# DRAM to DRAM copies written with the chunk, not the partition, as their outermost dimension

## The chip, the cores and the metric

The kernel runs on one core of one Trainium2 chip. The metric is the device time of one execution in microseconds (us); lower is better.

## The reference

Two transformer-like blocks in a row over 512 tokens of width 1024, all in float32. What matters here is the feed-forward part, which comes four times (two layers of the first block, and twice in the second), and what stands around it:

```python
# first block, each of two layers
x = layer_norm(DN_ALPHA * x + mix, ln_mix_g[i], ln_mix_b[i])       # mix: conformer_conv, then attention @ b_wo
g = causal_dwconv(x @ w_gate, conv_w, conv_b)
ffn = (silu(g) * (x @ w_up)) @ w_down                              # w_down: 2816 x 1024
ple = sigmoid(x @ ple_w_gate) * (p @ ple_w_proj)
x = layer_norm(DN_ALPHA * x + ffn + ple, ...)
# second block
x = x + 0.5 * rms_norm(swiglu(rms_norm(x), ff1_gate, ff1_up, ff1_down))
x = x + rms_norm(hybrid_mixer(rms_norm(x)))                        # w_in, attentions, w_out
x = x + 0.5 * rms_norm(swiglu(rms_norm(x), ff2_gate, ff2_up, ff2_down))
```

## The kernel before

All weights lie in one DRAM array `ws` of chunks, each 128 partitions x 1024 floats (512 KB), in the order in which they are used: pw1, pw2, ple0, gateup0, down0, qkv, wo, ple1, gateup1, down1, gateup2, down2, hybrid, wout, gateup3, down3. `CHUNK[name]` is the first chunk of a part.

A chunk goes through a fixed line. SP loads it into one of four slots of `raw` (line 604; `load` waits until the chunk four before it is done, `chunk_done >= c - 3`). ACT writes its high part to `wH` (`high`, line 1849), DVE or POOL the low part to `wL` (POOL's `split`, line 690), and TensorE multiplies three products per tile (high by high, high by low, low by high; lines 953 to 955 and 986 to 988). Each engine works in the order of its program, and waits on semaphores. ACT and DVE also do the norms, the attention's element-wise work and the evictions in that same order, and SP's loads wait in order too.

The four down products (instances 0 to 3) are computed in a scheme of seven products for eight, and need sums of quarters of neighbouring weight chunks. These sums are made in DRAM by accumulating DMAs that POOL issues (`first_sum` to `fourth_sum`, lines 753 to 782), into the DRAM arrays `firsts` (44 pieces of 128 x 512), `sums` (44 pieces of 128 x 1024) and `thirds`. Before any sum of an instance, its bases are copied there from `ws`, by 12 copies that POOL issues in `copy_base(inst, n)`:

- n = 0 to 5, pair copies into `sums`: two chunks each, but the last has one (`PAIR_COPIES`, NP = 11). Source: every second chunk of `ws`.
- n = 6 to 8, half copies into `firsts`: the right halves of 4, 4 and 3 chunks (`HALF_COPIES`).
- n = 9 to 11, copies into `thirds`, of the same size.

`bases_there(inst)` (a wait of POOL for all 12) stands ahead of the instance's first sum. POOL issues the copies long before the sums: for instance 0 one after each `split` from chunk 20 on (the last chunks of pw2, and ple0); for instance 1 during qkv, right before the sums, which then take one `split` each; for instance 2 right after those sums, during the last attention heads, wo and ple1; for instance 3 one with each rope of the hybrid stage, where the chunks' low parts are on DVE (line 3352):

```python
for i in ROPES:
    if ROPES.index(i) < COPIES:
        copy_base(3, ROPES.index(i))
    ...
    pool.tensor_tensor(low, whole, fp(high), ALU.subtract).then_inc(rope_low, 1)
```

The DMAs of SP run on queue q1, those of ACT on q10, those of POOL on q0, all on the core's same 16 DMA engines.

Of the kernel before, what the change touches and what calls it, by code (L numbers as in the profile page):

```python
# [13 lines left out]
S = 512  # L14
D = 1024
# [182 lines left out]
def build_block(nc, ws, xT, xN, pT, params, consts, rope, w1, rows, out):  # L198
    with ExitStack() as ctx:
# [3 lines left out]
        def sem(name):  # L203
            return ctx.enter_context(nc.semaphore(name))
# [158 lines left out]
        bases_copied = sem("bases_copied")  # L363
# [199 lines left out]
        firsts = nc.dram_tensor("firsts", (4 * NP, P, S), F32).ap()  # L563
        sums = nc.dram_tensor("sums", (4 * NP, P, D), F32).ap()
# [121 lines left out]
        def _(pool):  # L686
# [42 lines left out]
            def copy_base(inst, n):  # L729

                d0, p0, k = CHUNK[f"down{inst}"], NP * inst, n - len(PAIR_COPIES)
                if k < 0:
                    a, b = PAIR_COPIES[n]
                    pool.dma_start(sums[p0 + a:p0 + b].rearrange("k p n -> p k n"),
                                   ws[d0 + 2 * a + 1:d0 + 2 * b:2].rearrange("k p n -> p k n")).then_inc(bases_copied, 16)
                elif k < len(HALF_COPIES):
                    a, b = HALF_COPIES[k]
                    pool.dma_start(firsts[p0 + a:p0 + b].rearrange("k p n -> p k n"),
                                   ws[d0 + 2 * a:d0 + 2 * b:2, :, S:D].rearrange("k p n -> p k n"))\
                        .then_inc(bases_copied, 16)  # L740
                else:
                    a, b = HALF_COPIES[k - len(HALF_COPIES)]
                    pool.dma_start(thirds[inst, :, a * S:b * S].rearrange("p (k n) -> p k n", n=S),
                                   ws[d0 + 2 * a:d0 + 2 * b:2, :, S:D].rearrange("k p n -> p k n"))\
                        .then_inc(bases_copied, 16)
# [168 lines left out]
            for inst in range(3):  # L914
                if inst < 2:
                    for n in range(COPIES):
                        split(begun // SLOTS, begun % SLOTS)
                        copy_base(inst, n)
                        begun += 1
                if inst == 1:  # L920
                    for n in range(NP + 2):
                        split(begun // SLOTS, begun % SLOTS)
                        sums_of_step(1, n)
                        begun += 1
                    for n in range(COPIES):
                        split(begun // SLOTS, begun % SLOTS)
                        copy_base(2, n)
                        begun += 1
                splits(begun, CHUNK[f"gateup{inst}"] + 2 * SEVEN_FROM[inst] + (2 if PAIRED[inst] == 1 else 0))
                plain_splits(inst)  # L930
                down_parts(inst)
                begun = CHUNK[f"down{inst}"] + DOWN
            splits(begun, lo)
# [3 lines that stand above are left out]
                whole, high, low = rope_parts(i)  # L937
                pool.wait_ge(rope_high, ROPES.index(i) + 1)
                pool.tensor_tensor(low, whole, fp(high), ALU.subtract).then_inc(rope_low, 1)
# [2729 lines left out]
```

## Time and profile before

| | us |
|---|---|
| median of 3 runs | 2263.4 (2263.01 to 2266.91) |
| the profiled execution | 2263.4, its span 2261.8 |
| TensorE busy | 2195.7 (97%), granted clock 0.997 |
| DVE / ACT / POOL busy | 1644.0 / 1199.5 / 720.7 |
| DMA, software queue q0 | 92.29 MB, 19.3% of the 16 engines |
| DMA, SP's queue q1 | 242.91 MB, 32.0% |

The span is the time from the first to the last instruction of the core. Start times below are counted from its start. An engine's idle time before an instruction is put down to what released it. A DMA row tells the time from its issue to its landing.

### The profile page before, as it was taken

How to read it: one execution, taken by the hardware profiler on the slowest of the kernel's cores; microseconds unless marked ns; L12 is line 12 of the kernel's file. 1: busy time of each engine (PE TensorE's matmuls, PEld its weight loads, DVE VectorE, ACT ScalarE, POOL GpSimd, SP SyncE). 2: the span in 40 equal slices, each digit the busy share in tenths (PEclk: the TensorE clock that was granted, in tenths of full speed). 3: DMA queues.
4: the chain of work that ended last, by engine and by line, in shares of the span. 5: the costliest groups of instructions: out<-in, count | busy, mean ns of one | idle time of the engine just before them, and what ended most of it. 6: DMA issues, size and time to landing. Idle time of an engine off the chain costs nothing.

```text
span 2261.8 us, 37043 instructions
## 1 busy us (share of the span) xinstructions
PE 2195.7 (97%) x13094; PEld 1886.0 (83%) x13094; DVE 1644.0 (73%) x2447; ACT 1199.5 (53%) x2126; POOL 720.7 (32%) x482
## 2 busy tenths in 40 slices
PE   8999999999999999999999999999899999999998
PEld 6767898888888787899987899988778768899986
DVE  6966656678744345766698888888658972899898
ACT  6665444456655545443465644456645674444475
POOL 6944444321236535322102322221112343311101
PEclk9999999999999999999999999999999999999999
DMA  6636465675458864332264256695354593223364
GB/s 207 197 117 246 147 154 140 152 209 192 159 198 170 193 237 139 118 102 97 98 214 163 75 139 145 144 244 189 136 190 150 123 148 93 101 96 110 102 223 144
DMA packets 117497, 350.75 MB, mean 155 GB/s; under 512 B 12496, under 2 KB 12496, under 8 KB 117328
## 3 DMA queue, kind: packets, MB, share of 16 engines
q1 hardware_dynamic: 76320, 242.91, 32.0%
q0 software_dynamic: 36928, 92.29, 19.3%
q10 hardware_dynamic: 4144, 14.16, 1.9%
q8 instruction: 65, 1.06, 0.2%
q14 instruction: 40, 0.33, 0.0%
HBM read 338.76 MB, written 94.37 MB: 191 GB/s over the span
## 4 chain that ended last, share of the span: by engine, by line
PE 75%; DVE 10%; ACT 6%; DMA 5%; issue 2%; POOL 1%; DVEq 0%; SPq 0%; ACTq 0%; POOLq 0%
PE banks L953 9%; PE banks L955 8%; PE banks L954 8%; PE banks L1162 5%; PE banks L1164 5%; PE banks L1163 5%; PE banks L1251 4%; PE banks L1253 4%; PE banks L1252 4%; DMA raw<-ws 4%; PE banks L1296 3%; PE banks L1298 3%; PE banks L1297 3%; PE banks L986 2%; PE banks L988 2%
## 5 line engine op out<-in xcount | busy, mean ns | idle before, releaser
L1849 ACT ACTIVATE wH<-raw 128x1024 fp32r<-128x1024 f32 x363 | 380.9, 1052 | 419.3 <-DMA raw<-ws 138.5
L690 POOL TENSOR_TENSOR wL<-raw,wH 128x1024 fp32r<-128x1024 f32 x110 | 282.4, 2572 | 447.5 <-ACT wH L1849 444.0
L953 PE MATMUL banks<-xH,wH 128*128 128x512 f32 (+1 forms) x1080 | 413.4, 383 | 11.4 <-DVE xL L2587 7.4
L954 PE MATMUL banks<-xL,wH 128*128 128x512 f32 (+1 forms) x1080 | 407.8, 378 | 0.0
L955 PE MATMUL banks<-xH,wL 128*128 128x512 f32 (+1 forms) x1080 | 407.7, 377 | 0.0
L953 PEld LDWEIGHTS banks<-xH,wH 128*128 128x128 f32 x1080 | 203.7, 189 | 57.0 <-DVE wL L2592 8.5
L955 PEld LDWEIGHTS banks<-xH,wL 128*128 128x128 f32 x1080 | 203.6, 188 | 38.0
L954 PEld LDWEIGHTS banks<-xL,wH 128*128 128x128 f32 x1080 | 203.9, 189 | 35.4
L853 POOL TENSOR_TENSOR wL<-raw,wH 128x1024 fp32r<-128x1024 f32 x36 | 100.6, 2796 | 187.0 <-ACT wH L1849 187.0
L1162 PE MATMUL banks<-wH,mixXH 128*128 128x512 f32 x312 | 122.8, 393 | 12.0 <-DVE mixXL L2996 7.0
L1163 PE MATMUL banks<-wH,mixXL 128*128 128x512 f32 x312 | 121.5, 389 | 0.0
L1164 PE MATMUL banks<-wL,mixXH 128*128 128x512 f32 x312 | 121.5, 389 | 0.0
L1162 PE MATMUL banks<-xL,mixXH 128*128 128x512 f32 x304 | 118.4, 390 | 2.6 <-DVE mixXL L3000 2.6
L1163 PE MATMUL banks<-xL,mixXL 128*128 128x512 f32 x304 | 118.3, 389 | 0.0
L1164 PE MATMUL banks<-xH,mixXH 128*128 128x512 f32 x304 | 118.3, 389 | 0.0
L897 POOL TENSOR_TENSOR tmp<-tmp 128x1024 f32<-128x1024 f32 x12 | 34.7, 2902 | 258.3 <-ACT tmp L2162 258.3
L2963 DVE TENSOR_TENSOR wL<-raw,wH 128x1024 fp32r<-128x1024 f32 x80 | 98.9, 1236 | 9.1 <-ACT wH L1849 9.0
L2963 DVE TENSOR_TENSOR xH<-raw,xL 128x1024 fp32r<-128x1024 f32 x76 | 92.5, 1217 | 7.6 <-ACT xL L1849 7.6
L2857 DVE TENSOR_TENSOR wL<-raw,wH 128x1024 fp32r<-128x1024 f32 x72 | 87.8, 1219 | 5.8 <-ACT wH L1849 1.7
L1251 PE MATMUL banks<-mixXH,wH 128*128 128x256 f32 x288 | 82.8, 287 | 5.9 <-DVE hW L3079 5.7
L763 POOL DMA_DIRECT2D sums<-firsts x44 | 38.4, 872 | 145.7 <-DMA raw<-ws 102.4
L1849 ACT ACTIVATE xL<-raw 128x1024 fp32r<-128x1024 f32 x76 | 78.2, 1049 | 7.6 <-DMA raw<-firsts 4.5
(416 smaller groups left out, 6230.4 us busy)
## 6 DMA issues: line engine op xcount, KB each, us to landing
raw<-ws SPq DMA_DIRECT2D x327, 512.0 KB, 3.3
raw<-sums SPq DMA_DIRECT2D x44, 512.0 KB, 4.2
sums<-ws POOLq DMA_DIRECT2D x20, 1024.0 KB, 6.4
firsts<-ws POOLq DMA_DIRECT2D x44, 256.0 KB, 5.0
sums<-firsts POOLq DMA_DIRECT2D x44, 256.0 KB, 5.8
thirds<-ws POOLq DMA_DIRECT2D x44, 256.0 KB, 6.3
sums<-sums POOLq DMA_DIRECT2D x44, 256.0 KB, 5.7
raw<-ws SPq DMA_DIRECT2D x44, 256.0 KB, 3.3
```

The costliest lines, as they stand in the source:

```text
L690: pool.tensor_tensor(wL[:, j, :], raw[:, j, :], fp(wH[:, j, :]), ALU.subtract).then_inc(low_ready, 1)
L853: pool.tensor_tensor(wL[:, i % SLOTS, :], raw[:, i % SLOTS, :], fp(wH[:, i % SLOTS, :]), ALU.subtract)\
L953: pe.matmul(bank, wH[:, slot, cols], rh, start=start, stop=False)
L954: pe.matmul(bank, wH[:, slot, cols], rl, start=False, stop=False)
L955: return pe.matmul(bank, wL[:, slot, cols], rh, start=False, stop=stop)
L1162: pe.matmul(ps[bank], high, w_high, start=start, stop=False, skip_group_check=True)
L1163: pe.matmul(ps[bank], low, w_high, start=False, stop=False, skip_group_check=True)
L1164: return pe.matmul(ps[bank], high, w_low, start=False, stop=False, skip_group_check=True)
L1251: pe.matmul(out, w_h[:, m], x_h[:, k, :], start=start and k == 0, stop=False, skip_group_check=True)
L1252: pe.matmul(out, w_h[:, m], x_l[:, k, :], start=False, stop=False, skip_group_check=True)
L1849: act.activation(high_slot(c)[:, 0:w], raw_slot(c)[:, 0:w], ACT.Copy).then_inc(high_ready, 1)
L2963: dve.tensor_tensor(low_slot_of(c)[:, 0:w], raw_slot(c)[:, 0:w], fp(high_slot(c)[:, 0:w]), ALU.subtract)\
```

## The change

In `copy_base` the pair copies and the half copies lose their rearrangement on both sides. Before, both access patterns are (partition, chunk, columns); now they are (chunk, partition, columns), as the arrays lie in DRAM. The same bytes go to the same places, by the same number of DMAs, at the same places of POOL's program, with the same semaphore. The copies into `thirds` stay as they are.

```diff
                 if k < 0:
                     a, b = PAIR_COPIES[n]
-                    pool.dma_start(sums[p0 + a:p0 + b].rearrange("k p n -> p k n"),
-                                   ws[d0 + 2 * a + 1:d0 + 2 * b:2].rearrange("k p n -> p k n")).then_inc(bases_copied, 16)
+                    pool.dma_start(sums[p0 + a:p0 + b], ws[d0 + 2 * a + 1:d0 + 2 * b:2]).then_inc(bases_copied, 16)
                 elif k < len(HALF_COPIES):
                     a, b = HALF_COPIES[k]
-                    pool.dma_start(firsts[p0 + a:p0 + b].rearrange("k p n -> p k n"),
-                                   ws[d0 + 2 * a:d0 + 2 * b:2, :, S:D].rearrange("k p n -> p k n"))\
-                        .then_inc(bases_copied, 16)
+                    pool.dma_start(firsts[p0 + a:p0 + b], ws[d0 + 2 * a:d0 + 2 * b:2, :, S:D]).then_inc(bases_copied, 16)
```

## Rows read from the trace of the kernel before

**Rows 1.** The page: busy us, share of the span and instructions of each engine.

```profile
PE 2195.7 (97%) x13094; PEld 1886.0 (83%) x13094; DVE 1644.0 (73%) x2447; ACT 1199.5 (53%) x2126; POOL 720.7 (32%) x482
```

**Rows 2.** The page: DMA issues, count, KB each, median us from issue to landing.

```profile
sums<-ws POOLq DMA_DIRECT2D x20, 1024.0 KB, 6.4
...
sums<-ws POOLq DMA_DIRECT2D x4, 512.0 KB, 5.0
```

**Rows 3.** The page: groups, count, busy us, mean ns, idle us before, releaser.

```profile
L1849 ACT ACTIVATE wH<-raw 128x1024 fp32r<-128x1024 f32 x363 | 380.9, 1052 | 419.3 <-DMA raw<-ws 138.5
L690 POOL TENSOR_TENSOR wL<-raw,wH 128x1024 fp32r<-128x1024 f32 x110 | 282.4, 2572 | 447.5 <-ACT wH L1849 444.0
```

**Rows 4.** The page: DMA packets by size, and the two instruction queues.

```profile
DMA packets 117497, 350.75 MB, mean 155 GB/s; under 512 B 12496, under 2 KB 12496, under 8 KB 117328
...
q8 instruction: 65, 1.06, 0.2%
q14 instruction: 40, 0.33, 0.0%
```

**Rows 5.** DMA view of 626.7 to 628.4 us: queue, packets, MB, share of engines.

```profile
q0 software_dynamic: 87, 0.73, 100.7%
```

**Rows 6.** DMA views: 629.3 to 630, 634.9 to 635.3, 635.6 to 637.4, 638.6 to 640.4.

```profile
raw<-ws SPq DMA_DIRECT2D x1, 512.0 KB, 3.2
...
raw<-ws SPq DMA_DIRECT2D x1, 512.0 KB, 6.9
...
q0 software_dynamic: 170, 0.70, 102.6%
...
q1 hardware_dynamic: 117, 0.42, 59.9%
```

**Rows 7.** Timeline of POOL, five of the pair copies: start us, us.

```profile
165.62 0.74 POOL L734 DMA_DIRECT2D sums<-ws  x1
...
606.28 0.72 POOL L734 DMA_DIRECT2D sums<-ws  x1
...
784.45 0.75 POOL L734 DMA_DIRECT2D sums<-ws  x1
...
818.52 0.72 POOL L734 DMA_DIRECT2D sums<-ws  x1
...
1623.63 0.75 POOL L734 DMA_DIRECT2D sums<-ws  x1
```

**Rows 8.** Timeline of SP, the load behind each of these copies.

```profile
168.31 0.34 SPq L604 DMA_DIRECT2D raw<-ws  x1
...
614.09 0.33 SPq L604 DMA_DIRECT2D raw<-ws  x1
...
788.28 0.33 SPq L604 DMA_DIRECT2D raw<-ws  x1
...
821.04 0.33 SPq L604 DMA_DIRECT2D raw<-ws  x1
...
1629.43 0.33 SPq L604 DMA_DIRECT2D raw<-ws  x1
```

**Rows 9.** Timeline of ACT: five conversions; first and last of nine in instance 3.

```profile
175.52 1.06 ACT L1849 ACTIVATE wH<-raw 128x1024 fp32r<-128x1024 f32 x1 [6.31 <-DMA raw<-ws]
...
617.69 1.06 ACT L1849 ACTIVATE wH<-raw 128x1024 fp32r<-128x1024 f32 x1 [1.56 <-DMA raw<-ws]
...
791.77 1.06 ACT L1849 ACTIVATE wH<-raw 128x1024 fp32r<-128x1024 f32 x1
...
827.97 1.06 ACT L1849 ACTIVATE wH<-raw 128x1024 fp32r<-128x1024 f32 x1 [5.45 <-DMA raw<-ws]
...
1634.47 1.06 ACT L1849 ACTIVATE wH<-raw 128x1024 fp32r<-128x1024 f32 x1 [3.97 <-DMA raw<-ws]
...
1652.08 1.06 ACT L1849 ACTIVATE wH<-raw 128x1024 fp32r<-128x1024 f32 x1 [3.83 <-PE banks L955]
...
1710.83 1.06 ACT L1849 ACTIVATE wH<-raw 128x1024 fp32r<-128x1024 f32 x1 [3.85 <-PE banks L955]
```

## The prediction

> **What bounds the kernel now.** I read the page first. TensorE is busy for 2195.7 of 2261.8 us [rows 1], so all its idle time together is 66 us, and whatever makes it wait adds to the time almost one for one. A faster transfer can give back only a part of those 66 us. A stalled transfer has no such limit.
>
> The change touches no arithmetic. It touches how 36 copies from DRAM to DRAM are written, so the second view is the list of DMA issues. In all four down products together there are 24 pair copies, 20 of them of two chunks (1 MB) and 4 of one chunk (512 KB) [rows 2], and by the code 12 copies of half chunks into firsts (8 of 1 MB, 4 of 768 KB). A two-chunk copy lands 6.4 us after its issue. The one-chunk copy is the odd one: the page counts 117497 packets, of which 117328 are under 8 KB, so 169 are not; 65 are instruction packets on q8 and 40 on q14, and 64 are left, 16 for each of the 4 one-chunk copies [rows 4]. So 512 KB went out as 16 packets of 32 KB, and no other copy went out that way. With k = 1 the pattern is contiguous memory, and the program flattened it into long pieces; with k = 2 and partitions outermost it could not, and 4 KB packets came out.
>
> The third view is who waits for a weight load. Each 512 KB chunk that SP loads goes through ACT (high part, 1.05 us) and then POOL or DVE (low part, 2.57 us on POOL) [rows 3] before TensorE may use it. SP loads a chunk when the one four before it is done, so TensorE has a stock of three. ACT takes its work in order; when it waits for a load, all its other work stands behind it.
>
> The fourth view is the one that decides: what a load does when a copy was issued before it. Undisturbed it lands after 3.2 us; issued at 635.1 us, just behind a half copy, it lands after 6.9. Between 635.6 and 637.4 us the copy's queue q0 alone has 170 packets and 102.6% of the sixteen engines, and q1, on which the load had been issued at 635.1, has none; between 638.6 and 640.4 q1 has 117 packets and q0 next to nothing [rows 6]. The two queues do not take turns packet by packet: the load is served when the copy in front of it is through. A share that never passes about 100% says also that an engine serves one packet at a time.
>
> **The change part by part.** *Pair copies.* The patterns become (2, 128, 1024) in place of (128, 2, 1024). Bytes, issues, order and semaphores stay. Within one chunk memory is contiguous on both sides, so I expect what the one-chunk copy shows: long pieces, of 32 KB or more. Between the two chunks the source jumps, so the outermost dimension is 2. The question is over how many of the sixteen engines such a transfer is dealt. No row shows a transfer with a small outermost dimension. One bound is all sixteen, as now: 64 KB for each engine, change nothing. The other is one engine per step of the outermost dimension: 512 KB on each of two engines. Today's transfers are dealt along the 128 partitions, their outermost dimension, and I take the second bound by that likeness.
>
> The Trainium skill ("DMA: Bandwidth & Descriptors", section "Why a DMA increments its semaphore by 16 and not by 1") states that the engines used are the largest number up to 16 that divides the slowest dimension of both patterns, and that a software-generated transfer on fewer than 16 takes consecutive engines from a rotating cursor. That is 2 engines for a pair, 4 or 3 for the half copies, and by it the sum is the one below; with all sixteen it would be nothing. No run here shows it.
>
> How long are two engines busy? The page's list gives no rate of one engine, so I take two rows. Between 626.7 and 628.4 us, when a one-chunk copy's long packets and the end of the copy before it were all that moved, 0.73 MB took 100.7% of sixteen engines [rows 5]: 26.7 GB/s each, so 19.7 us for 512 KB. The 170 packets of [rows 6] took 1.8 x 16 x 1.026 / 170 = 0.174 us each, 22.3 us for the 128 packets' worth. The first row has the packets that I expect and is the nearer; I take 19.7 and keep 22.3 for the range. Today the 64 KB on each engine take 2.6 us (16 x 0.16), so a changed copy is on its engines 17.1 us longer. It lands at 6.4 + 17.1 = 23.5 us after its issue, and a load behind it, with 8 packets of its own on each engine (1.3 us), at 24.8. That a load needs all sixteen engines (it runs over 128 partitions) makes it matter little which two the copy has.
>
> Now the places. What each costs is 24.8 less the time from the copy's issue [rows 7] to the moment when ACT took the chunk [rows 9]; that the chunk's load was issued behind the copy stands in [rows 8].
> - Instance 0: copy 165.62, load 168.31, ACT 175.52: 14.9. The layer norm's work on ACT stands behind it, so I count all of it.
> - Instance 1: copy 606.28, load 614.09, ACT 617.69: 13.4.
> - Instance 2: copy 784.45, load 788.28, ACT 791.77, ahead of the last attention head's work: 17.5. Then copy 818.52, load 821.04, ACT 827.97, all three later by that much: 15.3.
> - Instance 3: copy 1623.63, load 1629.43, ACT 1634.47: 14.0. The other four copies come while TensorE is ahead of nothing but its stock; chunks pass at (1710.83 - 1652.08) / 8 = 7.3 us [rows 9]. A load half a spacing behind the copy is ready at 24.8 + 3.6 = 28.4 us after it, and wanted at 3.7 + 22.0 = 25.7: 2.7 each, 10.8.
>
> Sum: 14.9 + 13.4 + 17.5 + 15.3 + 14.0 + 10.8 = 85.9 us. The other pair copies overlap with those counted (their loads wait already) and are taken as nothing. The profiled execution took 2263.4 us, which is also the median of the three runs: 2349 us.
>
> *Half copies.* Rows of 2 KB with gaps in the source, so the pieces stay short; 4 engines (3 for the last) are busy for 256 KB each, 64 packets of 4 KB (the size of the half copy's in [rows 6]) or 10.2 us instead of 2.6. A load behind one lands about 15 us after it, and the stock of three chunks (22 us less 3.6 for the conversion) covers that: nothing taken. If the cover is gone, 7.6 us each. The first sum waits for all copies, but three third copies, one to a chunk, lie between the last half copy and it, 22 us or more against 15, so that wait does not appear.
>
> *POOL.* It spends about 0.73 us on issuing a copy [rows 7]; fewer pieces could shorten this a little, at most 36 x 0.73 = 26 us of an engine busy for 32% of the span. Nothing.
>
> Lower end of the sum: if ACT's order costs nothing and only TensorE's stock counts, a copy costs 28.4 less the load's lag behind it less 22.0: 3.7 (lag 2.7), 0 (7.8), 2.6 (3.8), 3.9 (2.5), 0.6 (5.8), and the 10.8: 21.6 us, 2285. Upper end: the four copies of instance 3 make ACT wait in full, 24.8 - 3.7 - 7.3 = 13.8 each in place of 2.7, +44; and the engines need 22.3 us, +2.6 at nine places, +23: 85.9 + 67 = 153, 2417.
>
> **The rivals.**
> - *Not slower: the copies are still dealt over all sixteen engines.* Then a pair copy is 16 pieces of 64 KB, or the pieces stay 4 KB, and each engine is busy for 2.4 to 2.8 us as now. For it: the one-chunk copy, whose memory was flattened, did go out as 16 packets. Against it: that memory is one contiguous stretch and could be cut in 16, and the pair's source is not. It decides if the outermost dimension is not what deals. Time: 2263, with 1 or 2 us either way for the shorter issue.
> - *Slower still: the two engines are always the same two.* Then five copies stand in one line, 5 x 19.7 = 98 us per instance, and a load waits for all those in front. 20 x 19.7 = 394 us less the stock of 22 us for each instance: +306, 2569. Nothing in the profile speaks for or against it.
> - *Loads get through between the long packets.* An engine that changed queues after each long packet would still put a packet ahead of each of a load's 8, the same 19.7 us. Only if the load's 8 passed together would it wait 2.4 us. The order in [rows 6] speaks against it. Time: 2263 to 2268.
> - *Faster.* A copy on few engines leaves the others to the loads, and the waits of ACT for loads are 138.5 us [rows 3]; but TensorE, with its stock, hardly felt them: it idles 66 us in all [rows 1], over the whole span. A gain above 4.5 us would need most of what lies in the copies' stretches.
>
> **How the numbers follow.** Two engines and a line in front of the loads: 0.80. All sixteen, or loads that pass: 0.11 (0.08 and 0.03). Always the same two: 0.06. Faster: 0.03. The predicted time is that of the first, 2349, and its own range is 2285 to 2417. That range may hold nine in ten of its case, 0.72, so the range for all reaches down to the unchanged case, and the rounding goes up: 2262 to 2420. Within 0.2% (4.5 us) is about what a measurement of this kernel tells from no change. Slower 0.86, same 0.11, faster 0.03.
>
> **What would show it.** In the changed profile: the copies sums<-ws of 1 MB land after some 23 us instead of 6.4, and firsts<-ws after some 14; packets of 8 KB and more rise from 169 by 320 (20 copies of 16, if 64 KB) or 640 (32 KB); raw<-ws landings near 24 us beside copies, and near 3.2 elsewhere; ACT's wait for raw<-ws above 138.5 us by 100 or more; TensorE idle above 66 us by about the time lost, all of it in four stretches (from 160, 590, 785 and 1620 us on); the down products themselves as before. Landings near 6 us would refute the dealing. Landings of 22 us with loads that still land in 3 to 7 us would refute the line. Both as said and a time near 2285 would mean that ACT's order cost nothing.

## The result, and the profile after

The change made the kernel slower: 2373.7 us (median of 4 runs, 2373.03 to 2378.75) against 2263.2 us for the kernel before in the same session, 110.5 us more, a ratio of 1.049 [1.0471, 1.0508]. The profiled execution took 2371.8 us, its span is 2370.1 us. The forecast was 2349 us.

The page of the changed kernel (its lines are numbered three lower: L1846 is the L1849 of [rows 3], L983 the 986 of before):

```profile
PE 2221.8 (94%) x13094; PEld 1904.4 (80%) x13094; DVE 1646.4 (69%) x2447; ACT 1199.4 (51%) x2126; POOL 718.2 (30%) x482
...
DMA packets 124408, 350.82 MB, mean 148 GB/s; under 512 B 24208, under 2 KB 24208, under 8 KB 123920
...
L1846 ACT ACTIVATE wH<-raw 128x1024 fp32r<-128x1024 f32 x363 | 380.6, 1051 | 520.4 <-DMA raw<-ws 263.0
```

Four readings. No engine has more instructions than in [rows 1]. ACT's wait for chunk loads grew from 138.5 us [rows 3] to 263.0, by 124.5. The packets of 8 KB and more are 124408 - 123920 = 488, against 169 [rows 4]. And TensorE's span splits cleanly: idle 2370.1 - 2221.8 = 148.3 us against 66.1, so 82.2 us more, and busy 26.1 us more [rows 1] for the same 13094 matmuls. 82.2 + 26.1 = 108.3, the whole difference of the two spans.

**The copies and the loads.** POOL issued its first pair copies at 164.82 and 168.17 us. The DMA view of 167.15 to 169.35 us, in which the first of them begins, then that of 182 to 188 us, in which more copies and two loads are under way (queue, packets, MB, share of 16 engines):

```profile
q0 software_dynamic: 2, 0.13, 19.4%
...
q0 software_dynamic: 20, 1.31, 50.6%
q1 hardware_dynamic: 20, 0.08, 3.4%
```

Two packets of 64 KB begin, and no third for 2 us: one copy, two engines. In the later stretch a packet of 64 KB takes 0.506 x 16 x 6 / 20 = 2.43 us, eight engines are busy with them (so four copies in a row do not share engines), and for 20 packets of the copies exactly 20 packets of SP's loads, 4 KB each, have passed. The engines that hold both serve the two queues in turn, one packet of each. A load has 8 packets on each engine, and the copy's share on its two engines is 8 packets too.

The load issued behind the first of these copies, and three others (timeline of SP, then the landing of the load at that time):

```profile
170.88 0.34 SPq L604 DMA_DIRECT2D raw<-ws  x1
raw<-ws SPq DMA_DIRECT2D x1, 512.0 KB, 20.8
...
825.28 0.33 SPq L604 DMA_DIRECT2D raw<-ws  x1
raw<-ws SPq DMA_DIRECT2D x1, 512.0 KB, 20.3
...
886.28 0.33 SPq L604 DMA_DIRECT2D raw<-ws  x1
raw<-ws SPq DMA_DIRECT2D x1, 512.0 KB, 21.1
...
1730.76 0.34 SPq L604 DMA_DIRECT2D raw<-ws  x1
raw<-ws SPq DMA_DIRECT2D x1, 512.0 KB, 22.0
```

The same load as the first of [rows 8] took 7.1 us before. ACT's takes that answer to [rows 9] now have the waits in the brackets:

```profile
191.78 1.06 ACT L1846 ACTIVATE wH<-raw 128x1024 fp32r<-128x1024 f32 x1 [20.01 <-DMA raw<-ws]
...
644.02 1.06 ACT L1846 ACTIVATE wH<-raw 128x1024 fp32r<-128x1024 f32 x1 [14.09 <-DMA raw<-ws]
...
672.35 1.06 ACT L1846 ACTIVATE wH<-raw 128x1024 fp32r<-128x1024 f32 x1 [9.14 <-DMA raw<-ws]
...
845.61 1.06 ACT L1846 ACTIVATE wH<-raw 128x1024 fp32r<-128x1024 f32 x1 [16.98 <-DMA raw<-ws]
...
907.51 1.06 ACT L1846 ACTIVATE wH<-raw 128x1024 fp32r<-128x1024 f32 x1 [20.31 <-DMA raw<-ws]
```

**TensorE's stalls.** Its timeline, the matmul at the end of each long stall:

```profile
202.36 0.76 PE L983 MATMUL banks<-wH,pH 128*128 128x512 f32 x1 [15.37 <-issue]
...
645.61 0.69 PE L1483 MATMUL banks<-con,vT 128*128 128x128 f32 x2 [11.93 <-ACT vT L2309]
...
672.44 0.80 PE L950 MATMUL banks<-xH,wH 128*128 128x512 f32 x1 [7.68 <-ACTq L2312]
...
851.74 0.47 PE L1514 MATMUL banks<-con,beta 128*128 128x128 f32 x1 [16.86 <-DVE beta L3206]
...
914.53 0.77 PE L983 MATMUL banks<-wH,pH 128*128 128x512 f32 x1 [12.11 <-issue]
...
1723.20 0.80 PE L950 MATMUL banks<-xH,wH 128*128 128x512 f32 x1 [10.00 <-DVE wL L3349]
...
1787.66 0.40 PE L1654 MATMUL banks<-bcon 128*128 128x128 bf16 x2 [8.16 <-POOL dkL L936]
1816.13 0.39 PE L1654 MATMUL banks<-bcon 128*128 128x128 bf16 x2 [4.55 <-POOL dkL L936]
```

Half of these matmuls read no weights (L1483, L1514 and L1654). They wait for an operand of the attention (`vT`, `beta`, `dkL`) that ACT makes, or that DVE or POOL makes from ACT's results, while ACT stands at a late chunk.

Where the 108 us lie was read by setting the start of each matmul in one trace against that of the same matmul in the other. The lag is 2.6 us before the first copy of the new form begins, which is no effect of the change. It grows by 12.2 us in instance 0, by 23.3 in instance 1, by 35.3 in instance 2 and by some 36 in instance 3, and returns to the same level within some 2 us between them.

### The profile page after: what moved, and what is told of

Read it like the earlier page. It is cut to its first block, busy times and chain, and to the rows that moved or that the text cites. A ratio compares the mean times of both kernels' runs of the same rounds, so it can differ in the third digit from the quotient of the medians.

```text
span 2370.1 us, 37043 instructions
## 1 busy us (share of the span) xinstructions
PE 2221.8 (94%) x13094; PEld 1904.4 (80%) x13094; DVE 1646.4 (69%) x2447; ACT 1199.4 (51%) x2126; POOL 718.2 (30%) x482
## 2 busy tenths in 40 slices
DMA packets 124408, 350.82 MB, mean 148 GB/s; under 512 B 24208, under 2 KB 24208, under 8 KB 123920
## 4 chain that ended last, share of the span: by engine, by line
PE 71%; DMA 11%; DVE 8%; ACT 6%; issue 3%; POOL 1%; DVEq 0%; SPq 0%; ACTq 0%; POOLq 0%
DMA raw<-ws 10%; PE banks L950 8%; PE banks L951 8%; PE banks L952 8%; PE banks L1159 5%; PE banks L1161 5%; PE banks L1160 5%; PE banks L1248 4%; PE banks L1250 4%; PE banks L1249 4%; PE banks L1293 3%; PE banks L1295 3%; PE banks L1294 3%; PE banks L983 2%; PE banks L984 2%
## 5 line engine op out<-in xcount | busy, mean ns | idle before, releaser
L1846 ACT ACTIVATE wH<-raw 128x1024 fp32r<-128x1024 f32 x363 | 380.6, 1051 | 520.4 <-DMA raw<-ws 263.0
L2695 DVE SCALAR_TENSOR_TENSOR xL<-banks,par,xH 128x256 fp32r<-128x256 f32 x96 | 39.2, 478 | 76.7 <-ACT xH L1984 56.6
L3199 DVE TENSOR_TENSOR_SCAN banks<-banks,st 128x384 f32<-128x384 f32 (+2 forms) x64 | 48.4, 813 | 51.6 <-ACT banks L2328 51.6
```

The lines of the kernel that those rows point to most:

```text
L1846: act.activation(high_slot(c)[:, 0:w], raw_slot(c)[:, 0:w], ACT.Copy).then_inc(high_ready, 1)
```

## Experiments

All are edits of the kernel before, and all were timed in three rounds beside it (its medians 2264.3 to 2265.6 us).

**1. The pair copies alone.**

```diff
-                    pool.dma_start(sums[p0 + a:p0 + b].rearrange("k p n -> p k n"),
-                                   ws[d0 + 2 * a + 1:d0 + 2 * b:2].rearrange("k p n -> p k n")).then_inc(bases_copied, 16)
+                    pool.dma_start(sums[p0 + a:p0 + b], ws[d0 + 2 * a + 1:d0 + 2 * b:2]).then_inc(bases_copied, 16)
```

> Only the pair copies are written chunk first; the half copies stay as before. If the loss comes from pair copies that hold two engines for 19.7 us each, nearly all of it is here: +95 to +110 us over before. If the half copies (about 10 us on four engines) have a real share, the loss is smaller, +60 to +90. If the half copies are all of it: 0.

Measured: 2370.8 us, +106.6, ratio 1.0472 [1.0444, 1.0499]. The pair copies are nearly the whole effect. The page of this run:

```profile
DMA packets 114937, 350.76 MB, mean 148 GB/s; under 512 B 14736, under 2 KB 14736, under 8 KB 114448
```

This line tells over how many engines the copies go, for the whole execution. The packets under 512 B rose by 14736 - 12496 [rows 4] = 2240, which is 20 pair copies x 8 pieces x 14 engines: an engine without a share of a copy gets one tiny packet for each piece that a sharing engine gets. With 16, 32 and 128 pieces on each of two engines (runs 5, 6 and 4 below) the rise is 4480, 8960 and 35840, again 20 x pieces x 14. So the number of engines that share a copy is read off and not guessed.

**2. The half copies alone.**

```diff
-                    pool.dma_start(firsts[p0 + a:p0 + b].rearrange("k p n -> p k n"),
-                                   ws[d0 + 2 * a:d0 + 2 * b:2, :, S:D].rearrange("k p n -> p k n"))\
-                        .then_inc(bases_copied, 16)
+                    pool.dma_start(firsts[p0 + a:p0 + b], ws[d0 + 2 * a:d0 + 2 * b:2, :, S:D]).then_inc(bases_copied, 16)
```

> Only the half copies are written chunk first. Line theory with TensorE's stock of three chunks as cover: 0 to +5 us, loads behind a half copy land after up to 14 us. If that cover does not hold because ACT's other work stands behind the load: +10 to +40 us.

Measured: 2263.4 us, -0.9, ratio 0.9999 [0.9985, 1.0013]. Their landings, from the DMA issues of this run:

```profile
firsts<-ws POOLq DMA_DIRECT2D x8, 1024.0 KB, 10.5
...
firsts<-ws POOLq DMA_DIRECT2D x4, 768.0 KB, 14.8
```

The page of this run has 21968 packets under 512 B, 9472 above [rows 4]. That is 8 copies x 64 pieces x 12 engines + 4 copies x 64 pieces x 13 engines: the half copies go out over 4 engines, and over 3 for the last, in 64 pieces each, as foretold. They cost nothing. That their short pieces and the stock of chunks are the reason was not tested by itself.

**3. Long pieces on all sixteen engines.** Each chunk is cut in 16 stripes of 32 KB, and the stripe is the outermost dimension.

```diff
-                    pool.dma_start(sums[p0 + a:p0 + b].rearrange("k p n -> p k n"),
-                                   ws[d0 + 2 * a + 1:d0 + 2 * b:2].rearrange("k p n -> p k n")).then_inc(bases_copied, 16)
+                    pool.dma_start(sums[p0 + a:p0 + b].rearrange("k (h p) n -> h k (p n)", h=16),
+                                   ws[d0 + 2 * a + 1:d0 + 2 * b:2].rearrange("k (h p) n -> h k (p n)", h=16))\
+                        .then_inc(bases_copied, 16)
```

> The pair copies keep long pieces, but a dimension of 16 (sixteenths of a chunk) is outermost, so that all sixteen engines share the copy: two pieces of 32 KB on each. If the dealing over two engines is the cause: within 5 us of before, loads as before. If long packets alone block the loads, on however many engines: slower by 10 us or more. A gain of up to 3 us is possible from fewer packets.

Measured: 2267.9 us, +3.6, ratio 1.0018 [1.0001, 1.0035]. The page of this run:

```profile
DMA packets 113016, 350.73 MB, mean 155 GB/s; under 512 B 12496, under 2 KB 12496, under 8 KB 112208
...
sums<-ws POOLq DMA_DIRECT2D x20, 1024.0 KB, 6.1
```

113016 - 112208 = 808 packets of 8 KB and more, 639 above [rows 4]: the pieces are long, 32 on each pair copy, and the copy lands as before. Its packets under 512 B are those of [rows 4]: no engine is without a share. Long pieces by themselves cost next to nothing.

**4. Two engines, short pieces.** As 1, with the pieces held at 4 KB (in the one-chunk copies too).

```diff
-                    pool.dma_start(sums[p0 + a:p0 + b].rearrange("k p n -> p k n"),
-                                   ws[d0 + 2 * a + 1:d0 + 2 * b:2].rearrange("k p n -> p k n")).then_inc(bases_copied, 16)
+                    pool.dma_start(sums[p0 + a:p0 + b], ws[d0 + 2 * a + 1:d0 + 2 * b:2],
+                                   max_dma_last_dim=4 * D).then_inc(bases_copied, 16)
```

> The pair copies are written chunk first, but cut in pieces of 4 KB, 128 for each of the two engines. If the load waits for all that stands in front of it on an engine (line theory), the piece's length does not matter: +90 to +120 us against before with the half copies left alone, like the pairs alone. If an engine changes queues after each packet, a load's 8 packets per engine wait for 8 x 0.16 us: within 5 us of before.

Measured: 2284.4 us, +20.1, ratio 1.0085 [1.0059, 1.011]. The pair copies land late, and yet most of the loss is gone:

```profile
sums<-ws POOLq DMA_DIRECT2D x20, 1024.0 KB, 13.8
```

This is the number of neither expectation, but it refutes a line in which a load waits for the whole copy: the two engines hold the same 512 KB each, and the loads mostly pass. (Where several pair copies are under way, a single landing cannot be told, because they all count on one semaphore; run 8 has copies that stand alone.)

**5 and 6. Two engines, pieces of 32 KB and of 16 KB.** As 4, with `max_dma_last_dim=32 * D` and `16 * D`:

```diff
-                                   max_dma_last_dim=4 * D).then_inc(bases_copied, 16)
+                                   max_dma_last_dim=32 * D).then_inc(bases_copied, 16)
```

> Pair copies over two engines as in the change, pieces of 32 KB in place of 64 KB (16 on each engine). A load behind 4 KB pieces landed some 4 us late, 20 to 30 such packets. Theory 1, a fixed number of packets (20 or more) goes ahead of a load: all 16 pieces do, loads land up to 22 us after issue, +100 us like the 64 KB pieces. Theory 2, the queues take turns one to one, so that 8 packets go ahead of a load's 8 on an engine: 8 x 1.21 = 10 us late, landing near 13 us, +20 to +50 us.

> The same with pieces of 16 KB, 32 on each of two engines. Theory 1 (20 to 30 packets ahead of a load): 12 to 18 us late, +50 to +90 us. Theory 2 (one to one, 8 ahead): 8 x 0.61 = 5 us late, landing near 8 us, about the cost of 4 KB pieces, +20 to +30 us.

Measured: 2349.7 us, +85.4, ratio 1.0372 [1.0351, 1.0393], with 32 KB; 2312.9 us, +48.6, ratio 1.0207 [1.0177, 1.0238], with 16 KB. Both times are nearer to what a fixed number of packets ahead would give (some +100, and +50 to +90) than to turns one to one (+20 to +50, and +20 to +30). The DMA views say otherwise. With 32 KB, 181 to 186 us:

```profile
q0 software_dynamic: 27, 0.88, 41.1%
q1 hardware_dynamic: 27, 0.11, 5.2%
```

With 16 KB, 180 to 184 us:

```profile
q0 software_dynamic: 43, 0.70, 41.1%
...
q1 hardware_dynamic: 43, 0.16, 10.0%
```

One for one again (q1's packets include 1 and 3 tiny ones): 27 and 27, 43 and 43, at 0.411 x 16 x 5 / 27 = 1.22 us and 0.411 x 16 x 4 / 43 = 0.61 us a piece. Turns alone would bring a load home at 3.2 [rows 6] + 8 pieces: 3.2 + 4.9 = 8.1 us with 16 KB, 3.2 + 9.8 = 13.0 with 32 KB. The same load as the first of [rows 8] landed after 10.5 and 16.1 us. So some 2.4 and 3.1 us come on top, which no run here explains. The times had two readings left, and run 10 sets them apart.

**7. Long pieces on eight engines.** As 3 with h = 8: stripes of 64 KB, two of them on each of eight engines.

```diff
-                    pool.dma_start(sums[p0 + a:p0 + b].rearrange("k (h p) n -> h k (p n)", h=16),
-                                   ws[d0 + 2 * a + 1:d0 + 2 * b:2].rearrange("k (h p) n -> h k (p n)", h=16))\
+                    pool.dma_start(sums[p0 + a:p0 + b].rearrange("k (h p) n -> h k (p n)", h=8),
+                                   ws[d0 + 2 * a + 1:d0 + 2 * b:2].rearrange("k (h p) n -> h k (p n)", h=8))\
```

> Pieces of 64 KB as in the change, but eighths of a chunk outermost, so eight engines with two pieces each, 4.9 us. Both theories: a load is at most 4.9 us late, which its slack covers: 0 to +8 us over before. If long packets alone were the cause, whatever the number of engines: +50 us or more.

Measured: 2267.2 us, +2.9, ratio 1.0016 [1.0003, 1.0029]. The page of this run:

```profile
DMA packets 113016, 350.74 MB, mean 155 GB/s; under 512 B 12816, under 2 KB 12816, under 8 KB 112528
```

It has 113016 - 112528 = 488 packets of 8 KB and more, as the changed kernel has, and 320 tiny ones above [rows 4]: 20 copies x 2 pieces x 8 engines without a share. The same 64 KB pieces, but only two stand before any load on an engine, 2 x 2.43 = 4.9 us, which the stock of chunks can cover.

**8. The pair copies of instance 3 alone.**

```diff
+                    if inst == 3:
+                        pool.dma_start(sums[p0 + a:p0 + b], ws[d0 + 2 * a + 1:d0 + 2 * b:2]).then_inc(bases_copied, 16)
+                    else:
+                        pool.dma_start(sums[p0 + a:p0 + b].rearrange("k p n -> p k n"),
```

> Chunk-first pair copies in instance 3 alone. If the instances add, this costs what the trace of the changed kernel shows for that stretch: +35 us (30 to 40). The prediction's own term for it was 24.8.

Measured: 2301.9 us, +37.7, ratio 1.0167 [1.0142, 1.0192]; the matmuls' lag gave 36 for this instance. Here only instance 3 has the new form, five copies of two chunks. Two of them stand alone on the queue and land after 25.6 and 24.4 us; the median is:

```profile
sums<-ws POOLq DMA_DIRECT2D x5, 23.0
```

**9 and 10. More packets in each load.** The loads of SP are cut into shorter pieces, alone (9) and together with the 16 KB pair copies of run 6 (10). The expectations speak of pieces of 2 KB; the number is read in bytes, and 512 B came out, so a load has 1024 packets, 64 on each engine in place of 8.

```diff
-                sp_e.dma_start(raw[:, j, :], ws[bass.ds(c, 1)].rearrange("o p n -> (o p) n"))\
+                sp_e.dma_start(raw[:, j, :], ws[bass.ds(c, 1)].rearrange("o p n -> (o p) n"),
+                               max_dma_last_dim=D // 2)\
```

> The kernel before, its copies untouched, but every chunk load of SP in pieces of 2 KB where it had 4 KB, so that a load has 16 pieces on each engine and not 8. It is the base for the next run. Both theories: a load takes a little longer (3.2 us become 3.5 to 4.5), TensorE's stock hides it, and the time stays within 10 us of before. If the packet count does not rise by some 45,000 (367 loads of 128 more), the pieces were put together again, and the pair of runs says nothing.

> Pair copies on two engines in pieces of 16 KB (as in the run that cost 48.6 us), and in addition loads in pieces of 2 KB. Theory 1, an engine serves one packet of each queue in turn: the load's 16 packets let 16 pieces of the copy go ahead and not 8, 8 x 0.61 = 4.9 us more at each of some nine places where ACT waits: 75 to 100 us above the base run. Theory 2, a fixed stock of the copy's pieces goes ahead, however many packets the load has: 45 to 55 us above the base run.

The count bears the size out: the packets under 2 KB are 273408 = 267 x 1024 more in run 9 than in [rows 4], and L604 issues 267 loads.

Measured: run 9, 2280.8 us, +15.2, ratio 1.0072 [1.005, 1.0094]; run 10, 2403.6 us, ratio 1.0615 [1.0592, 1.0637] to the kernel before, and 122.8 us above run 9. Page of run 9, then that of run 10:

```profile
DMA packets 356728, 350.73 MB, mean 154 GB/s; under 512 B 12496, under 2 KB 285904, under 8 KB 356560
```

```profile
DMA packets 361913, 350.79 MB, mean 146 GB/s; under 512 B 21456, under 2 KB 294864, under 8 KB 360400
...
L1850 ACT ACTIVATE wH<-raw 128x1024 fp32r<-128x1024 f32 x363 | 380.8, 1052 | 576.1 <-DMA raw<-ws 312.7
...
raw<-ws SPq DMA_DIRECT2D x1, 512.0 KB, 21.7
```

The same copies that cost 48.6 us under loads of 8 packets on each engine cost 122.8 under loads of 64. A fixed stock ahead would have left it at 45 to 55. By turns, 64 packets let the copy's whole share on an engine go ahead, 32 pieces of 0.61 us = 19.5 us; the last line above is the same load again, issued at 172.24, and it lands after 21.7 us, like the 20.8 of the changed kernel. Since the pieces were four times shorter than those of the expectation, the number foretold for turns (75 to 100) was that of a milder edit.

## Why the prediction was right or wrong

**Right, and shown.**
- *Long pieces.* The packets of 8 KB and more rose by 319 (320 foretold, and one packet fewer on q8).
- *Two engines for a pair.* Two packets at once for one copy, 2240 tiny packets from the 14 other engines (run 1), and landings of 25.6, 24.4 and in the median 23.0 us in run 8 against the 23.5 worked out. Runs 3 and 7, which differ from run 1 only in the outermost dimension (16 and 8 in place of 2) and the cut that goes with it, give +3.6 and +2.9 in place of +106.6. The rule of the Trainium skill ("DMA: Bandwidth & Descriptors", section "Why a DMA increments its semaphore by 16 and not by 1") agrees with that at 2, and the rotating cursor that it states agrees with eight engines busy at 182 to 188 us. "Always the same two" is refuted by the same row.
- *A load behind a pair copy lands some 24 us after the copy's issue.* 24.8 us from the copy's issue were foretold; the load issued 2.7 us behind the copy at 168.17 landed 20.8 us later, so 23.5 after it.
- *ACT's order.* Its wait rose by 124.5 us (100 or more foretold), and stalls end at matmuls that need no weight. The lower end of the range, where this cost nothing, was 2285.
- *Half copies nothing* (run 2: -0.9 us), on 4 and 3 engines. *POOL nothing:* it is busy 718.2 us against 720.7 [rows 1].

**Wrong, and by luck without effect on the sum: the line.** "The two queues do not take turns packet by packet: the load is served when the copy in front of it is through." They do take turns, 20 to 20, 27 to 27, 43 to 43. Runs 4, 6 and 5 refute the line: the same bytes on the same two engines cost 20, 49 and 85 us as the pieces grow from 4 to 16 and 32 KB. The lateness of a load came out right by a coincidence of numbers: with 64 KB pieces, a load's 8 packets let 8 pieces ahead, and 8 pieces are the whole copy; the prediction's own third rival had worked that out as "the same 19.7 us". The mistake was in the reading of [rows 6]. There q1 has no packets between 635.6 and 637.4 us, for a load issued at 635.1, and that was taken for a queue held back until the copy was through. But a load takes a while to its first packet anyway: in the changed kernel two copies hold four engines and twelve are free, and yet neither queue starts a packet between 170.9 and 172.3 us for the load issued at 170.88. What may have been waiting in [rows 6] is the rest, a microsecond or so. A stretch of the kernel before in which both queues had work at hand would have told. This is its DMA view of 171 to 174 us, beside the pair copies of instance 0:

```profile
q1 hardware_dynamic: 125, 0.47, 49.6%
q0 software_dynamic: 145, 0.54, 45.7%
```

Both run at once, in like numbers, and the copies issued at 168.7 and 171.8 are not through until well after 174.

The Trainium skill states this too ("DMA: Bandwidth & Descriptors", section "Queues, rings and completion order"): an engine goes round the queues that have work for it, one packet at a time. The 20 to 20 packets of the changed kernel agree. Had the prediction costed by it, the number would have been the same for this change, and the order of runs 4, 6 and 5 would have followed, though not their size (20, 49 and 85 us).

**Mis-sized: the sum, 85.9 us against 108.3 in the spans (110.5 in the medians).** By places, TensorE's idle time at each stall:

| | foretold | stall measured |
|---|---|---|
| instance 0 | 14.9 | 15.4 (1.6 of it there before) |
| instance 1 | 13.4 | 11.9 and 7.7 |
| instance 2 | 17.5 and 15.3 | 16.9 (1.9 more at 878.7) and 12.1 |
| instance 3, first | 14.0 | 10.0 |
| instance 3, the other four | 10.8 | 3.0, 8.2 and 4.5 |

- The idle time in all grew by 82.2 us, close to the 85.9, but with other parts, and that they cancel is luck too. Between the same matmuls it grew by 11.7, 18.9, 29.4 and 25.0 us in the four instances, 85.0 in all, where 14.9, 13.4, 32.8 and 24.8 were foretold, and shrank by some 3 elsewhere. The second stall of instance 1 (7.7 us) was not foretold: "the other pair copies overlap with those counted". They do not overlap once ACT has been delayed: POOL's copies follow its conversions, so a late chunk also delays the next copy, and that one meets another load (POOL issued the last two pair copies of this instance at 647.46 and 650.40 us, before the change at 621.16 and 624.25). In instance 3 the four later copies cost 15.7 us of idle time, 3.9 each where 2.7 was taken.
- *The term that was missing is the clock.* The prediction has no term for it, and TensorE is busy 26.1 us longer for the same matmuls. Three stretches of the changed kernel: the one of the first stall in which the granted clock is 0.50, then the first matmuls behind the stall, then the next (us; busy us and instructions by engine; granted clock, DMA share, GB/s):

```profile
190.72:207.79 17.07, 5.43 (x13) 4.29 (x14) 0.00 (x0) 9.51 (x17) 5.72 (x4) 0.50 0.41 158
202.30:208.00 5.70, 5.64 (x14) 4.46 (x15) 0.00 (x0) 5.33 (x11) 0.46 (x1) 0.52 0.38 141
208.00:215.00 7.00, 7.00 (x41) 6.03 (x40) 0.00 (x0) 6.81 (x11) 0.46 (x1) 1.00 0.13 57
```

The clock falls while TensorE stands idle, to the lower of its two levels (1.2 of 2.4 GHz), and is still there when the matmuls go on: 14 of them pass in 5.7 us, where 41 pass in the next 7. The trace has 13 such stretches at 0.50 before its end, and that of the kernel before has 3. Their sums, changed kernel first (TensorE only for the second):

```profile
sum 116.08, PE 61.10 PEld 50.40 DVE 38.67 ACT 61.56 POOL 34.74; mean PE 4.70 PEld 3.88 DVE 2.97 ACT 4.74 POOL 2.67
```

```profile
sum 10.23, PE 10.23; mean PE 3.41
```

TensorE worked 61.1 us at the lower level and 10.2 before. Work at half the clock takes twice as long, so half of the 50.9 us between them, 25.4 us, is what the clock cost: nearly all of the 26.1. Behind the ten stalls of the table TensorE worked 3.0 to 6.2 us each at the lower level, so each cost another 1.5 to 3.1 us (an estimate, from these rows). Over the whole execution the granted clock is 0.975 against 0.997.

So the step that made the forecast 25 us too low is the sum's rule that a stall costs its own length and no more.

**Open.** Why loads land 2 to 3 us later than turns alone would make them (runs 5 and 6) was not settled. Nor was the origin of the 20 us of run 4, in which the first late load of the series lands after 7.2 us as before (7.1). Some 8 us of them are TensorE's busy time (2203.7 us on the page of run 4, against 2195.7 [rows 1]), and the rest is waiting.

## What to carry to other kernels

For the copies of these runs, from DRAM to DRAM and issued by POOL, the outermost dimension (2, 3, 4, 8 or 16) was the number of DMA engines that they got, and the contiguous length inside set how long each packet held an engine. A copy with few engines and long pieces is slow for itself and for every load that crosses these engines. Before merging dimensions of a background copy, count the pieces on one engine, but no more than a load has packets there, and multiply by the time of a piece. If the product is more than the stock of loaded chunks covers, the engine that handles the loads in program order stands still, and with it all its other work. Add to every long stall of TensorE some 1.5 to 3 us for the lower clock behind it.

## What the runs showed of the hardware

- An engine alternates between two queues packet by packet, however unequal the packets: 16, 32 and 64 KB (2.43 us) against 4 KB were one to one. Hence a load of many short packets fares worse beside long ones: with 64 packets per engine in place of 8, the same copies cost 122.8 us in place of 48.6. Without the changed copies such loads cost 15.2 us by themselves.
- Few engines and long pieces hurt most together. The rise over the kernel before: 2 engines with 4, 16, 32 and 64 KB, +20.1, +48.6, +85.4, +106.6 us; 64 KB on 8 engines, +2.9; 32 KB on 16, +3.6.
- A copy on k engines puts one tiny packet (under 512 B) on each of the other 16 - k for every piece: 2240 more in run 1, 9472 in run 2, 320 in run 7, none in run 3. This count shows k in a profile.
- Longer pieces are no faster: 64 KB in 2.43 us is 27 GB/s for an engine, as were the rows of before (26.7 from [rows 5]).
- POOL's issue of a pair copy fell from about 0.72 to 0.59 us with fewer pieces, which no time shows, and rose to 1.09 us in run 4.
